# A fused decoder layer on eight cores: waits carried by instructions, weights kept as bf16, the convolution's root moved

**Profile.** The page is one execution under the profiler, slowest core; times in us unless marked ns, Lnnn a source line. Parts: engine busy times, 40 slices in busy tenths (PEclk is TensorE's granted clock), DMA queues, the critical chain, the costliest instruction groups (busy, mean ns, idle before and its releaser), DMA issues.

```text
span 3174.0 us, 63968 instructions; the slowest of 8 cores (3144.8 to 3174.0 us)
## 1 busy us (share of the span) xinstructions
PE 2696.1 (85%) x17504; PEld 1364.5 (43%) x17504; DVE 1546.0 (49%) x3589; ACT 1464.7 (46%) x3029; POOL 768.4 (24%) x1857
## 2 busy tenths in 40 slices
PE   3676898988898888988899888998889988889687
PEld 1343344534453354534544355443554435544233
DVE  4455555455645446454465434554246552242443
ACT  1242364146512573247822587225882248841321
POOL 2132142133212312133221322123112131122121
PEclk8767779968998899998999899997999989999889
DMA  7636426935396437944297532974318652169477
GB/s 157 129 56 121 74 49 131 165 59 121 77 181 106 101 61 148 172 79 116 48 179 133 115 61 48 181 126 109 61 35 155 118 103 63 17 108 159 112 122 131
DMA packets 105001, 340.23 MB, mean 107 GB/s; under 512 B 15712, under 2 KB 24416, under 8 KB 104544
## 3 DMA queue, kind: packets, MB, share of 16 engines
q0 software_dynamic: 73600, 261.51, 48.8%
q1 hardware_dynamic: 31072, 74.63, 7.3%
HBM read 572.40 MB, written 16.78 MB: 186 GB/s over the span
## 4 chain that ended last, share of the span: by engine, by line
PE 67%; DVE 9%; issue 8%; ACT 7%; DMA 5%; POOL 3%; DVEq 1%; ACTq 0%; POOLq 0%; SPq 0%
PE psb L637 27%; PE pss L582 11%; PE psb L690 9%; PE pso L601 5%; ACT P L855 4%; DMA WA<-wa 4%; PE pss L549 2%; PE pso L549 2%; PE pss L497 2%; PE pso L497 2%; ACT junk L746 2%; PE psb L476 1%; DVE TH L1377 1%; POOL RS L971 1%; POOL P L1000 1%
## 5 line engine op out<-in xcount | busy, mean ns | idle before, releaser
L855 ACT ACTIVATE P<-pss 128x512 bf16<-128x512 f32 (+1 forms) x1728 | 873.8, 530 | 486.7 <-PE pss L582 434.3
L637 PE MATMUL psb<-UTBF,WB 128*128 128x512 bf16 x3328 | 821.2, 388 | 37.6 <-DVE AT L1410 26.0
L582 PE MATMUL pss<-QS,KE 128*128 128x512 bf16 (+3 forms) x1152 | 431.0, 376 | 93.0 <-ACT P L855 87.7
L637 PEld LDWEIGHTS psb<-UTBF,WB 128*128 128x128 bf16 x3328 | 315.2, 100 | 378.9 <-issue 74.6
L690 PE MATMUL psb<-WB,AT 128*128 128x512 bf16 x1408 | 384.1, 410 | 2.8 <-DVE UTBF L1417 2.5
L965 POOL DMA_DIRECT2D WB<-wb x368 | 208.9, 569 | 657.4 <-PE psb L637 493.9
L601 PEld LDWEIGHTS pso<-VV,P 128*128 128x128 bf16 x4224 | 272.2, 99 | 179.9 <-issue 37.4
L601 PE MATMUL pso<-VV,P 128*128 128x65 bf16 x4224 | 322.2, 196 | 10.8 <-POOL P L1000 9.5
L896 ACT ACTIVATE TH<-psb 128x512 f32<-128x512 f32 x176 | 104.7, 595 | 362.2 <-PE psb L637 361.7
L1000 POOL TENSOR_SCALAR_AFFINE_SELECT P<-P 128x128 bf16<-128x128 bf16 x512 | 164.4, 329 | 433.7 <-ACT P L855 427.3
L1377 DVE SCALAR_TENSOR_TENSOR TH<-psb,RS,gpost_s 128x512 f32<-128x512 f32 x160 | 119.6, 747 | 281.4 <-POOL RS L971 263.6
(11 more groups left out here) (189 smaller groups left out, 3334.8 us busy)
## 6 DMA issues: line engine op xcount, KB each, us to landing
WB<-wb POOLq DMA_DIRECT2D x368, 512.0 KB, 6.3
WA<-wa POOLq DMA_DIRECT2D x120, 512.0 KB, 7.3
XT<-x SPq DMA_DIRECT2D x32, 512.0 KB, 7.3
H<-x SPq DMA_DIRECT2D x32, 512.0 KB, 5.0
out<-H SPq DMA_DIRECT2D x32, 512.0 KB, 2.9
gpost_s<-gpost SPq DMA_DIRECT2D x24, 512.0 KB, 8.6
WB<-wm POOLq DMA_DIRECT2D x8, 512.0 KB, 11.9
QS<-RO SPq DMA_DIRECT2D x128, 32.0 KB, 7.2
```

The lines of the kernel that those rows point to most:

```text
L582: pe.matmul(ps[:, qs], lhsT, rhs, start=True, stop=True).then_inc(*ev.up("pe_score", "s", br, c, h, j))
L637: ins = pe.matmul(ps[:, :], lhsT_of(k), rhs_of(k), start=(k == 0), stop=(k == 7), skip_group_check=True)
L855: act.activation(out=pt[:, qs], in_=SC.of("s", br, c, h, j)[:, qs], func=AF.Exp, scale=0.125).then_inc(*ev.up("act_exp", "bank_read", "s", ...
```

**Timings so far.**

- median of the runs shown (3177.8, 3181.15, 3321.5): 3181.15 us
- the profiled execution: 3175.0 us
- its span, first to last instruction, on core 6: 3174.0 us
- mean granted TensorE clock on core 6: 0.898
- spans of the eight cores: 3144.8 to 3174.0 us
- busy: TensorE, VectorE, ScalarE, POOL: 85%, 49%, 46%, 24%
- matmuls, wait instructions of TensorE in three lines: 17504; 3158, 1728, 1408
- DMA engines, mean busy share of queues q0 and q1: 48.8%, 7.3%

**Task.**

```
u   = rmsnorm(x); proj = u @ w_in            (1024 -> 2840 columns)
y_conv = bg * conv3(cg * xin)                512 wide
y_att  = gated sum of three attentions       8 heads of 64, 2 KV groups
         cmp: against 255 compressed blocks; picks the 16 best blocks of 64
         slc: causal, over the picked blocks;  win: causal, last 512 tokens
mixed = concat(rmsnorm(y_conv), rmsnorm(y_att))
h = x + rmsnorm(mixed @ w_out)
h = h + rmsnorm(cross_attention(rmsnorm(h), memory of 256 tokens) @ w_o_x)
h = h + rmsnorm((silu(g) * up) @ w_down)     g, up = rmsnorm(h) @ w_gate_up, 2816 wide
```

**Patch.** Four things are done together.

1. **Waits.** On TensorE `bank` returns the wait and `free_bank` puts it on the first matmul of the group. Waits that another wait in the same queue already covers are dropped: repeated ones in `pe_gu`, `pe_qx`, `pe_proj`, `pe_down`, `pe_out`, `pe_xs`, `pe_xv`; in `pe_value` the wait for the probability tile stands only where the tile is masked or one of a branch's last two, and on the matmul. ScalarE's buffer wait in `act_score` goes. On ScalarE, VectorE and POOL the last wait ahead of an instruction is carried by it.
2. **Weights.** Two arrays `kept_a`, `kept_b` in device memory hold bf16 copies. A tile of ring B is loaded with conversion by POOL at its first use and then stored by SP (`sp_keep`); of ring A chunk 0 and chunk 1 are loaded so, and chunk 1's is stored. All later loads are issued by SP (`sp_load`) from the copies, without conversion.
3. **The convolution's root.** `MTC` becomes the conv output times its gain, without the root, written in `dve_cproj`. The sum of squares is made per token (16 matmuls of one column). POOL (`pool_csum`) makes from it per token the mean, its reciprocal and products, and the attention half's root is taken of a value scaled by that reciprocal; the root behind `@ w_out` gets a scaled 1e-6. ScalarE's square root, VectorE's reciprocal and the four multiplies go.
4. **Smaller ones.** The gates' affine step moves to POOL once a chunk; `dve_value` loses an instruction for win and slc; `dve_pick` does its pattern adds for four tiles at once, takes column 15 of the sorted values in place of a reduction, and writes once; the picks and one bias of a chunk come one head later between the win tiles.

```diff
-        def pe_bank(r, *use):
+        def bank(r, *use):
             ps, before = r.take(*use)
-            if before:
-                pe.wait_ge(*ev.at("bank_read", *before))
-            return ps
+            return ps, (("bank_read", *before) if before else None)
+
+        def free_bank(ins, event):
+            if event:
+                ins._wait_ge(*ev.at(*event))
...
         def pe_value(br, c, tile):
...
-            pe.wait_ge(*ev.at("p", br, c, h, j))
...
             for tt in range(lo, hi):
                 ins = pe.matmul(po[:, tt * n:(tt + 1) * n], pt[:, tt * 128:(tt + 1) * 128], v, start=(first and tt == lo),
                                 stop=(end and tt == hi - 1), skip_group_check=True)
+                if tt == lo and (masked(br, c, j) or tile in tiles(br, c)[-2:]):
+                    ins._wait_ge(*ev.at("p", br, c, h, j))
...
         def pe_gu(c, ct, half, part):
             pe_weights("gu", c, ct, half, part)
-            pe.wait_ge(*ev.at("bank_read", "turn", "f", c, 3))
+            if (ct, half, part) == (0, 0, 0):
+                pe.wait_ge(*ev.at("bank_read", "turn", "f", c, 3))
...
         def act_score(br, c, tile):
-            pt, before = P.take(br, c, h, j)
-            if before:
-                act.wait_ge(*ev.at("pv", *before))
+            pt, _ = P.take(br, c, h, j)
             qs = slice(lo * 128, hi * 128)
-            act.wait_ge(*ev.at("s", br, c, h, j))
-            act.activation(...)
+            act.activation(...)._wait_ge(*ev.at("s", br, c, h, j))
...
         def act_csum(c):
             act.wait_ge(*ev.at("mm", "ysum", c))
-            act.activation(out=RB[:, :], in_=SC.of("ysum", c)[:, :], func=AF.Sqrt, bias=EPSC, scale=1.0 / 512)
+            act.activation(out=SUMS[:, 44:48], in_=SC.of("ysum", c)[:, 0:4], func=AF.Copy)
...
+        def pool_csum(c):
+            CONV = CONVS[c % 2]
+            pool.wait_ge(*ev.at("bank_read", "ysum", c))
+            if c > 1:
+                pool.wait_ge(*ev.at("mean", "out", 0, c - 2, 3))
+            pool.tensor_scalar(CONV[:, 0:4], SUMS[:, 44:48], 1.0 / 512, EPS, ALU.mult, ALU.add)
+            pool.tensor_tensor(CONV[:, 4:8], CONV[:, 0:4], POWER[:, 1:5], ALU.pow)
+            pool.tensor_scalar(CONV[:, 8:12], CONV[:, 0:4], EPS, None, ALU.mult)
+            pool.tensor_scalar(CONV[:, 12:16], CONV[:, 4:8], 1.0 / 512, None, ALU.mult)
+            pool.tensor_scalar(CONV[:, 16:20], CONV[:, 4:8], EPS, None, ALU.mult)
...
+        def sp_keep(use):
+            name = "A" if use in slot_order["A"] else "B"
+            array, row = slot_source(name, use)
+            if array != "wm" and first_use(name, use):
+                sp.wait_ge(*ev.at("w", *use))
+                sp.dma_start(out=kept_d[array][row], in_=slot_of[use][0][:, :])
+
+        def sp_load(name, n):
+            if n >= len(slot_order[name]) or cast_use(name, slot_order[name][n]):
+                return
+            use = slot_order[name][n]
+            buf, before = slot_of[use]
+            sp.wait_ge(*ev.at("w_used", *before))
+            if first_use(name, before):
+                sp.wait_ge(*ev.at("kept", *slot_source(name, before)))
+            array, row = slot_source(name, use)
+            sp.wait_ge(*ev.at("kept", array, row))
+            sp.dma_start(out=buf[:, :], in_=kept_d[array][row])
...
-            for stage, *a in order:
+            for n, (stage, *a) in enumerate(order):
+                for use in slot_begin.get(n, ()):
+                    sp_keep(use)
+                for use in slot_ends.get(n, ()):
+                    name = "A" if use in slot_order["A"] else "B"
+                    sp_load(name, slot_order[name].index(use) + len(W[name].bufs))
                 if stage == "unit" and a[0] == "a" and 4 * a[1] + a[2] + 2 < NT:
...
         def dve_cproj(c, ct, u):
...
+                dve.tensor_scalar(MTC[c % 2][:, ct, :], Y[:, ct, :], gcols[:, 32 + ct:33 + ct], None, ALU.mult)
...
-        def dve_csum(c):
-            dve.wait_ge(*ev.at("bank_read", "ysum", c))
-            dve.reciprocal(RB[:, :], RB[:, :])
-            dve.wait_ge(*ev.at("conv_rstd", c))
-            if c > 1:
-                dve.wait_ge(*ev.at("mm", "out", 0, c - 2, 3, 1))
-            for ct in range(4):
-                dve.scalar_tensor_tensor(out=MTC[c % 2][:, ct, :], in0=Y[:, ct, :], scalar=gcols[:, 32 + ct:33 + ct], in1=RB[:, :],
-                                         op0=ALU.mult, op1=ALU.mult)
```

More of the change, by code:

```diff
@@ L146, in attention_stages @@
     out.extend(branch("cmp", c, [(4 + i, (0.6, ("pick", c, 0, i))) for i in range(4)]))
-    between = [(1, (1.0, ("bias", c, 0)))] + [(i, (0.6, ("pick", c, 1, i))) for i in range(4)] + [(6, (1.0, ("bias", c, 1)))]
+    between = [(1, (1.0, ("bias", c, 0)))] + [(1 + i, (0.6, ("pick", c, 1, i))) for i in range(4)] + [(7, (1.0, ("bias", c, 1)))]
     out.extend(branch("win", c, between))
@@ L341, in lay_out @@
         slot_ends.setdefault(n, []).append(use)
+    slot_begin = {}
+    for n, stage in enumerate(order):
+        for ring_name, use in slots_of(stage):
+            if use not in [u for us in slot_begin.values() for u in us]:
+                slot_begin.setdefault(n, []).append(use)
+    first_uses = {}
+    for ring_name in ("A", "B"):
+        for use in slot_order[ring_name]:
+            source = slot_source(ring_name, use)
+            if source[0] == "wa" and use[1] == 0:
+                continue
+            first_uses.setdefault(source, use)
     es = ExitStack()
@@ L386, in lay_out @@
         W = {"A": WA, "B": WB}
-        SUMS = sb("SUMS", [128, 48], F32); RS = sb("RS", [128, 48], F32); POWER = sb("POWER", [128, 1], F32)
+        slot_of = {use: W[name].take(*use) for name in ("A", "B") for use in slot_order[name]}
+        SUMS = sb("SUMS", [128, 48], F32); RS = sb("RS", [128, 48], F32); POWER = sb("POWER", [128, 8], F32); CONVS = [sb("CONV%d" % i, [128, 20], F32) for i in range(2)]
         junk = sb("junk", [128, D], BF16)
@@ L553, in pe_csum @@
         def pe_csum(c):
-            ps = pe_bank(SC, "ysum", c)
+            ps, free = bank(SC, "ysum", c)
             pe.wait_ge(*ev.at("ysq", c, 3))
-            for ct in range(4):
-                ins = pe.matmul(ps[:, :], ones[:], YSQ[:, ct, :], start=(ct == 0), stop=(ct == 3))
+            for tt in range(4):
+                for ct in range(4):
+                    ins = pe.matmul(ps[:, tt:tt + 1], YSQ[:, ct, tt * 128:(tt + 1) * 128], ones[:, 0:1], start=(ct == 0), stop=(ct == 3),
+                                    skip_group_check=True)
+                    if (tt, ct) == (0, 0):
+                        free_bank(ins, free)
             ins.then_inc(*ev.up("pe_mm", "mm", "ysum", c))
@@ L1025, in gpsimd_program @@
                     pool_score(*a)
+                elif stage == "vg" and a[1] == 3:
+                    pool.tensor_scalar(GT[:, :, :], GT[:, :, :], 0.5, 0.5, ALU.mult, ALU.add)._wait_ge(*ev.at("vv", a[0], 3)).then_inc(*ev.up("pool_gates", "gates", a[0]))
+                elif stage == "csum":
+                    pool_csum(*a)
                 elif stage == "out" and a[3:] == [1, 3]:
```

337 lines of the change are left out of this document (182 added, 155 removed).

**Predicted.** TensorE's queue was taken to set the end, with 267 us of the chain as "issue". Terms -140 - 24 - 10 - 5 + 24 + 10 - 25 = -170 gave 3005 profiled, 3010 against the median; range 2870 to 3140.

**Outcome.** The kernel now needs 5.0% less time.

The changed kernel takes **3021 us** (median of four runs, 3017.0 to 3024.1), the kernel before, measured beside it, 3179: **0.9504** of its time, 95% interval 0.9486 to 0.9523, 158 us less. All times and ratios here are of executions in which no half of the chip's cores ran longer at a lower clock. 3010 was forecast, in a range of 2870 to 3140. The profiled execution's span is 3019.2 on core 2, with a mean granted clock of 0.918 there; on core 6, the one profiled before, it is 0.922 against 0.898.

What follows compares the result with a forecast made beforehand.

Steps and rivals of the forecast that it cites:

- Waits, -140: All engines' queues: carried or dropped waits shorten exposed "issue" steps, -140 us, with bounds of 0 and -230.
- 57% of all "issue": Chain of waits: of the 0.14 step some 0.06 stays and 57% goes; 55% of 267 us is 147.
- Root and tables, -24: Before each chunk's first exponential and the sines: table loads leave the path, 16 and 13 us, partly counted already; -24 (0 to -35).
- other cover, -10: VectorE sheds reciprocals and pick operations, POOL takes new ones; nearly all is cover: -10 us (+27 to -25).
- Kept weights, +29: Weights kept as bf16, loaded and stored by SP: worth +29 us, from loads sooner, SyncE's order later, first stores later.
- Hidden, -5: Weight loads from bf16 copies land in about 4 instead of 6.3 us, little of it awaited: -5 us (0 to -15).
- SyncE's order, +24: Ring A's reloads stand behind the QS moves in SP's queue: 4 us of TensorE in six chunks, +24 (0 to +47).
- The first stores, +10: Chunk 1: ring A's reloads wait until their slot's row is stored, 15 rows under 1 us each: +10 (0 to +30).
- Clock, -25: TensorE's clock rises as a quarter of the gaps go: -25 us (0 to -60); a mean over 0.91 would show it.
- The -230: Waits part if queues run ahead while they wait, only propagation staying: -230 us; as a rival 2875 us, chance 0.15.
- covered elsewhere: Rival: ScalarE's or VectorE's chain ends last where "issue" was, 3129 or 3096 us; chance 0.15.
- SP starves: Rival: reloads behind stores and moves at chunk ends starve TensorE, +252 against gains of 204, 3229 us; chance 0.08.

Runs made afterwards that it cites:

- small_only: Changed kernel with f32 loads, old root, all carried waits and the dropped waits of TensorE and the exp put back, unread stores left: 3194 us in one comparable run.
- f32_loads: Changed kernel with every weight load by GpSimd's queue from the f32 array, the 61 stores of kept rows left in: ratio 0.9582, +25 us.
- pool_kept: Changed kernel with its kept bf16 rows read back by GpSimd's queue instead of SyncE's: ratio 0.9503, 0 us against the changed kernel.
- late_moves: Changed kernel with SyncE's 16 query-row copies issued behind the second and fourth value projection in every chunk: ratio 0.9456, -15 us.

**Why the prediction was right, and where it wasn't.**

The time was 11 us off, 3021 for 3010. The steps under it miss by more, on both sides, so that it came so near is in part luck: the waits gave less than forecast, and the clock, the root and the interplay of the parts more.

1. **Waits, -140.** Measured 33 + 63 - 2 = 94 one at a time, with the clock that goes with it and some 18 for table loads in it, and known to some 30 us only; 114 if small_only's surplus is all theirs. The mechanism was right: a carried wait is not a separate one, and the step fell below 0.10. The size failed at taking 57% of all "issue". Adding up the whole chain by what stands on either side of each "issue": beside a wait instruction or between two engines it is 208 us before and 98 after, which is 53% gone; between two instructions of the same engine 54 before and 80 after. The forecast was near for the first kind and took the second, which grew as the chain moved to other pieces, for the same: 267 fell to 184, 83 us less, where 140 was forecast. That VectorE's steps are taken alike was right: its "issue" in the chain went from 96 to 60. "Issue" was forecast at 3 to 5% and is 6.1%. The counts of 6294 wait instructions led to nothing: the dropped ones cost nothing that can be measured, and pricing exposed steps and not counts was the choice that kept the sum near.
2. **Root and tables, -24, other cover, -10.** The root alone is worth 21 of it. That tables load ahead of a carried wait was right, at both places: idle time before the sines' loads 47.0 and now 0.1. In the undoing the tables' some 18 us come with ScalarE's waits, so root, tables and cover make 39 for a forecast of 34.
3. **Kept weights, +29.** No run undoes this part whole, since f32_loads keeps the stores. "Hidden, -5" was outside its bound of -15 in f32_loads, 25 us. But away from the stores the f32 loads cost about 6 us over 2000, so hidden they were, nearly; the sum has no term for f32 loads and stores that meet. SyncE's order, +24 from 4 us in six chunks, was nearly right: 3.4 a chunk, 19 in all. The first stores, +10, were sized too low: in the changed kernel chunk 1's compression stage is 42.3 us instead of 26.7, three stores take 30.8 us of its chain, and in small_only they cost about 35. An estimate from these: a kernel without part 3 would be 25 - 35 = -10, some 10 us faster than the changed kernel, where 29 was forecast. No run shows it. pool_kept shows what wasn't foreseen: with SyncE's order undone by going back to GpSimd's queue nothing is won, so GpSimd's queue cost about what SyncE's order does.
4. **Clock, -25.** The mean went from 0.898 to 0.922 on core 6, over the 0.91 asked for. The columns of all its matmuls take 2165 us at full speed before and 2158 after. Those that ran at the lower level took 188 us more before and 136 after: 52, where 25 was taken. The rest of the span, in which no column streams, is 821 and 715. 7 + 52 + 106 = 165 is the fall of that core's span (3174.0 to 3009.8). In the undoing the clock is a part of every step, so it isn't added to them.

The step of 0.05 instead of 0.14 agrees with the rule of the Trainium skill (Perfetto Trace Analysis, Tensor Engine Instruction) that the sequencer decodes on while an instruction waits in its wait queue. The -230 that the prediction made of it didn't come: "issue" fell by 83 us. The late landing of the copies in late_moves' chunk 0, 36.7 us for 19.9, agrees with the rule of the Trainium skill (DMA: Bandwidth & Descriptors, Queues, rings and completion order) that all DMAs of SP share one ring on each DMA engine; no run tells it from DMA engines that are merely busy.

Of the rivals, "covered elsewhere" has some truth, as ScalarE at 93.86% and the chain's 7.1% of exponentials show. Of "SP starves" only the waits behind the query moves were seen, 19 us of its 252.

**What to carry to other kernels.**

Let a wait be carried by the instruction that needs it wherever the queue runs dry, and don't hunt for waits that another wait of the queue covers: 4943 of these cost nothing that could be measured, 4085 of the others 33 us. On ScalarE a carried wait also lets a table load run before the release. When loads change queue, read what that queue holds up in front of them. A copy that is kept has to be stored once: price the stretch in which the stores meet the first loads, and when you undo such a part, undo its stores too.

**What the runs showed of the hardware.**

- A step from one engine's end to TensorE's start was 0.14 us with a separate wait and 0.05 with a carried one; to ScalarE's start 0.07 and 0.02.
- A ScalarE table load (1.28 us) began 2.6 us ahead of an exponential that carried its wait, and stood in the chain in full behind a separate one.
- 412 of the loads as f32, converted on the way, cost 25 us over the same loads as bf16 on the same queue, most of it within 200 us in which rows were stored too; later DMA shares of 0.92 and 0.93 over 100 us cost nothing.
- 61 stores of 512 KB cost about 35 us in small_only, by comparing the n-th weight load with that of the kernel before.
- SyncE's 16 copies of 32 KB took 10 us of its queue in chunk 7, and 27 us behind 2 MB still under way in late_moves' chunk 0.
